# State space stage: segment sums from two rounded parts, backward sources on ScalarE

## The diff under test

The decays `dtA` are split into a part rounded to float32r (`dtA hi`) and the rest (`dtA lo`). `segments` sums both parts with float32r matmuls, 8 per chunk in place of 4 float32 ones. `rf` and `rb` get a part dimension and one buffer each. GpSimd makes both parts of `rf` in two products; `rb` moves from VectorE to ScalarE, in 16 products (2 parts, 8 heads) of 128x128 per chunk. `sources` now waits for the segments of the chunk just before it.

```diff
-        rf = [m.sb(f"rf{s}", [P, HEADS, P]) for s in range(2)]
-        rb = [m.sb(f"rb{s}", [P, HEADS, P]) for s in range(2)]
+        rf = m.sb("rf", [P, 2, HEADS, P], F32R)
+        rb = m.sb("rb", [P, 2, HEADS, P], F32R)
+        triR = m.sb("triR", [P, 2, P], F32R)
+        dtAs = [m.sb(f"dtA{n}", [P, NT, NDT], F32R) for n in ("hi", "lo")]
...
             def segments(t, s):
-                pe.wait_ge(rf_ready, t + 1)
+                pe.wait_ge(rf_ready, 2 * t + 2)
...
-                    pe.matmul(seg[:, hs, :], tri[:, GT, :], rf[s][:, hs, :], start=True, stop=False)
-                    mm = pe.matmul(seg[:, hs, :], tri[:, LT, :], rb[s][:, hs, :], start=False, stop=True)
+                    for d, r in ((0, rf), (1, rb)):
+                        for part in range(2):
+                            mm = pe.matmul(seg[:, hs, :], triR[:, d, :], r[:, part, hs, :],
+                                           start=(d + part == 0), stop=(d + part == 2))
...
# ScalarE
+            def sources(t, s):
+                act.wait_ge(seg_mm, t + 2)
+                for part, of in enumerate(dtAs):
+                    for h in range(HEADS):
+                        out = act.mul(rb[:, part, h, :], tri[:, GE, :], of[:, bass.ds(t, 1), HEADS + h].bitcast(F32))
+                out.then_inc(rb_ready, 1)
...
                 if ahead >= 1:
                     tokens(t + 1, 1 - s)
                     exponent(t + 1, 1 - s)
+                if ahead == 2:
+                    sources(t + 2, s)
...
+            for n, tr in enumerate((GT, LT)):
+                act.copy(triR[:, n, :], tri[:, tr, :])
+            act.wait_ge(tables, 5)
+            sources(0, 0)
             tokens(0, 0)
             exponent(0, 0)
+            sources(1, 1)
...
# GpSimd
             def sources(t, s):
-                pool.wait_ge(seg_mm, t + 1)
-                a = dtA[:, bass.ds(t, 1), 0:HEADS].rearrange("p t h -> p (t h)").unsqueeze(2).broadcast_to([P, HEADS, P])
-                pool.tensor_tensor(rf[s][:], a, tri[:, LE:LE + 1, :].broadcast_to([P, HEADS, P]), ALU.mult).then_inc(rf_ready, 1)
+                pool.wait_ge(seg_mm, t + 2)
+                for part, of in enumerate(dtAs):
+                    a = of[:, bass.ds(t, 1), 0:HEADS].bitcast(F32).rearrange("p t h -> p (t h)").unsqueeze(2).broadcast_to([P, HEADS, P])
+                    pool.tensor_tensor(rf[:, part], a, tri[:, LE:LE + 1, :].broadcast_to([P, HEADS, P]), ALU.mult).then_inc(rf_ready, 1)
...
# VectorE
+            dve.tensor_copy(dtAs[0][:], dtA[:]).then_inc(tables, 1)
+            dve.wait_ge(tables, 4)
+            dve.tensor_tensor(dtAs[1][:], dtA[:], dtAs[0][:].bitcast(F32), ALU.subtract).then_inc(tables, 1)
...
-            def sources(t, s):
-                dve.wait_ge(seg_mm, t + 1)
-                dve.tensor_tensor(rb[s][:], over(dtA[:, bass.ds(t, 1), HEADS:], [P, HEADS, P]),
-                                  tri[:, GE:GE + 1, :].broadcast_to([P, HEADS, P]), ALU.mult).then_inc(rb_ready, 1)
```

More of the change, by code:

```diff
@@ L1007, in _ @@
             pool.wait_ge(const_in, 80)
-            pool.wait_ge(tables, 3)
+            pool.wait_ge(tables, 5)
             def sources(t, s):
-                pool.wait_ge(seg_mm, t + 1)
-                a = dtA[:, bass.ds(t, 1), 0:HEADS].rearrange("p t h -> p (t h)").unsqueeze(2).broadcast_to([P, HEADS, P])
-                pool.tensor_tensor(rf[s][:], a, tri[:, LE:LE + 1, :].broadcast_to([P, HEADS, P]), ALU.mult).then_inc(rf_ready, 1)
+                pool.wait_ge(seg_mm, t + 2)
+                for part, of in enumerate(dtAs):
+                    a = of[:, bass.ds(t, 1), 0:HEADS].bitcast(F32).rearrange("p t h -> p (t h)").unsqueeze(2).broadcast_to([P, HEADS, P])
+                    pool.tensor_tensor(rf[:, part], a, tri[:, LE:LE + 1, :].broadcast_to([P, HEADS, P]), ALU.mult).then_inc(rf_ready, 1)
             def body(t, tt, s, ahead):
@@ L1104, in body @@
                     dve.tensor_tensor(xdt[s][:, d], xtok[s][:], a, ALU.mult).then_inc(xdt_ready, 1)
-                if ahead == 2:
-                    sources(t + 2, s)
                 if ahead >= 1:
@@ L1131, in _ @@
             dve.wait_ge(sf_zero, 1)
-            sources(0, 0)
-            sources(1, 1)
             mask_cb(0, 0)
```

## What the kernel has to compute

```python
a_cs = jnp.cumsum(dtc * A.reshape(g, r), axis=2)
diff = a_cs[:, :, :, None] - a_cs[:, :, None, :]
tri = jnp.tril(jnp.ones((CHUNK, CHUNK), dtype=bool))[:, :, None, None]
Lm = jnp.exp(jnp.where(tri, diff, -jnp.inf))
cb = jnp.einsum('bclgn,bcsgn->bclsg', Cc, Bc)
y_diag = jnp.einsum('bclsgr,bcsgrp->bclgrp', cb[..., None] * Lm, xdt)
```

## Where the time went without the edit

| | us |
|---|---|
| median of three runs (3811.43 to 3818.25) | 3817.47 |
| the profiled execution, its time | 3811.89 |
| its span | 3810.1 |
| busy in the span: TensorE, VectorE, ScalarE, GpSimd | 3494.3, 2418.0, 1824.8, 443.2 |
| stretch 690 to 762 (72 us): TensorE, VectorE, ScalarE, GpSimd busy | 63.5, 61.5, 12.3, 29.7 |
| stretch 762 to 835 (73 us): the same | 66.6, 66.3, 14.2, 30.5 |
| ScalarE, one 128x256 copy to `btok`, mean | 0.378 |
| ScalarE, one 128x512 copy to `xtok`, mean | 0.585 |
| segment matmuls of one chunk, first start to the next work's start | 762.14 to 765.58 |
| starts of the psy addition (L1120) in three chunks that follow each other | 702.13, 718.36, 731.49 |

### Profiler output for the unedited kernel

One profiled execution on the slowest core, in us unless ns is written; L12 is line 12 of the kernel. 1 busy time (PEld: TensorE's weight loads), 2 busy tenths in 40 slices (PEclk: granted clock), 3 DMA queues, 4 the chain that ended last, 5 costly groups with the idle time before them and its releaser, 6 DMA issues. The chain is left out here.

```text
span 3810.1 us, 62111 instructions
## 1 busy us (share of the span) xinstructions
PE 3494.3 (92%) x20180; PEld 3089.1 (81%) x20180; DVE 2418.0 (63%) x3972; ACT 1824.8 (48%) x3108; POOL 443.2 (12%) x399
## 2 busy tenths in 40 slices
PE   8999698785980899999999999999999999999993
PEld 6888687563540889899898998998989989899993
DVE  6421166785558667667676676766767667577674
ACT  3222265110110556556565565655656556556564
POOL 0010153432330000000000000000000000000002
PEclk9999899786995899999999999999999999999996
DMA  4221333113220777777777777777777777777775
GB/s 160 78 67 65 74 88 90 35 31 110 98 87 13 240 231 234 238 236 229 235 237 227 235 231 234 235 231 232 229 237 235 227 233 234 223 236 222 237 236 185
DMA packets 238842, 688.84 MB, mean 181 GB/s; under 512 B 52608, under 2 KB 68768, under 8 KB 238400
## 3 DMA queue, kind: packets, MB, share of 16 engines
q1 hardware_dynamic: 222240, 628.47, 51.4%
q0 software_dynamic: 15552, 54.72, 5.3%
q10 hardware_dynamic: 864, 3.15, 0.2%
HBM read 635.81 MB, written 50.43 MB: 180 GB/s over the span
## 5 line engine op out<-in xcount | busy, mean ns | idle before, releaser
L1723 PE MATMUL moe_gu<-moe_xgT,moe_whi 128*128 128x384 f32 x5632 | 1626.1, 362 | 7.1 <-issue 3.5
L1855 DVE TENSOR_TENSOR moe_wlo<-moe_raw,moe_whi 128x1024 fp32r<-128x1024 f32 x1056 | 1290.0, 1223 | 480.2 <-ACT moe_whi L1809 476.8
L1724 PE MATMUL moe_gu<-moe_xgT,moe_wlo 128*128 128x192 f32 x5632 | 1410.5, 250 | 0.0
L1809 ACT CAST moe_whi<-moe_raw 128x1024 fp32r<-128x1024 f32 x1056 | 1106.0, 1048 | 484.2 <-PE moe_dnp L1739 389.1
L1724 PEld LDWEIGHTS moe_gu<-moe_xgT,moe_wlo 128*128 128x128 f32 x5632 | 1078.9, 192 | 0.4
L1723 PEld LDWEIGHTS moe_gu<-moe_xgT,moe_whi 128*128 128x128 f32 x5632 | 1060.5, 188 | 12.3 <-issue 4.8
L1816 ACT COPY moe_part<-moe_gu 128x384 f32<-128x384 f32 x352 | 168.7, 479 | 449.0 <-PE moe_gu L1724 437.5
L1861 DVE TENSOR_TENSOR moe_guv<-moe_gu,moe_part 128x384 f32<-128x384 f32 x352 | 196.2, 557 | 282.9 <-ACT moe_part L1816 281.3
L1688 POOL DMA_INDIRECT tmp_acc<-moe_og_s,moe_srow_s x16 | 25.8, 1614 | 2263.2 <-ACT moe_og_s L1841 2263.2
L1735 PE MATMUL moe_dns<-moe_whi,moe_hid 128*128 128x512 f32 x704 | 275.9, 392 | 0.0
L1738 PE MATMUL moe_dnp<-moe_whi,moe_hid 128*128 128x512 f32 x704 | 275.6, 392 | 0.0
(11 more groups left out here) (258 smaller groups left out, 4117.2 us busy)
## 6 DMA issues: line engine op xcount, KB each, us to landing
moe_raw<-in_w_ffn SPq DMA_DIRECT2D x1056, 512.0 KB, 3.9
prj_wraw<-in_w_in SPq DMA_DIRECT2D x12, 1024.0 KB, 5.3
att_raw<-tmp_qkT SPq DMA_DIRECT2D x32, 384.0 KB, 6.9
prj_share<-in_xT SPq DMA_DIRECT2D x6, 1024.0 KB, 10.4
tmp_qkT<-prj_share POOLq DMA_DIRECT2D x24, 256.0 KB, 2.7
ssd_xb<-tmp_xbc SPq DMA_DIRECT2D x12, 512.0 KB, 3.9
mix_xr<-in_x SPq DMA_DIRECT2D x12, 512.0 KB, 3.7
tmp_h<-mix_h POOLq DMA_DIRECT2D x12, 512.0 KB, 3.0
```

The source lines that it names most:

```text
L1723: pe.matmul(out[:, a, 0:2 * CAP], whi[c][:, j, :], x, start=(j == 0), stop=False)
L1724: mm = pe.matmul(out[:, a, 0:CAP], wlo[c][:, j, :], x[:, 0:CAP], start=False, stop=(j == KD - 1))
L1809: act.copy(whi[c][:], raw[c][:]).then_inc(hi_done, 1)
L1855: dve.tensor_tensor(wlo[c][:], raw[c][:], whi[c][:].bitcast(F32), ALU.subtract).then_inc(lo_done, 1)
```

## Expected

The prediction took each chunk's chain of VectorE's W and xdt products, then y matmuls, as the bound, stretched by GpSimd. It summed 3817.5 + 24 = 3841 us, range 3824 to 3858.

## On the chip

Slower: a run takes 0.53% more time than it did.

The changed kernel takes 3833.89 us (median of five runs, 3828.84 to 3840.43) against 3812.51 us for the kernel before, now also a median of five (3810.35 to 3818.25), a ratio of 1.0053 with a 95% interval of 1.0036 to 1.0069: slower by about 20 us. The profiled execution took 3840.43 us (span 3838.4), at the top of that range; the one before took 3811.89 us.

What follows compares the result with a forecast made beforehand.

Steps and rivals of the forecast that it cites:

- the GpSimd term: In VectorE's W-to-xdt chain: second rf product adds 1.9 to 2.4 us per chunk, 21 to 26 us over eleven chunks.
- the clock: TensorE's y matmuls: some y runs may get the low clock, a few us more.
- the start: Start of the stage: costs about 1 us.
- the segments always end early: Next chunk's segment matmuls end just after the first W starts, so rf begins there, inside VectorE's chain.
- Faster segment matmuls end no wait there: TensorE before the y matmuls: it idles 12.2 us in all waiting for xdt, so faster segment matmuls end no wait.
- only lengthen TensorE's wait for xdt: Segment matmuls fall from 3.4 to about 1.7 us per chunk, which only makes TensorE wait longer for xdt.
- ScalarE: Sixteen ScalarE products, 4 to 5 us per chunk, fit into its idle time.
- VectorE's 1.2 us rb product: Its removal from VectorE was given no gain, since it ran under the y matmuls.

## Afterwards

### Why the prediction came out as it did

In each chunk VectorE makes two W and three xdt products, TensorE then does the 16 small y matmuls of W and xdt into `psy`, and VectorE adds `psy` up. The chain is the time from the first W product to the first y matmul, the y part that from there to the addition. `rf` and `rb` are the sources of the segment matmuls.

**The total.** Forecast were 3841 us, 24 us slower; measured 3833.89, about 20 us slower (ratio 1.0053). The time lies in the range, but the sum met it with two terms that were off in opposite directions, so that it is close is in part luck. About 5 of the 7 us between the two times come from the kernel before, forecast from a median of 3817.5 us and now at 3812.51. The sum was also not complete: its 24 us are the middle of the GpSimd term alone (21 to 26), and the clock ("a few us more") and the start (1 us) were named but not added.

**Main cause, as measured.** TensorE stands idle longer before the y matmuls, for xdt 27.2 us in place of 12.2, and does more of them at 1.2 GHz: the y part grew by 14.4 us in the stage, more than the chain (8.6). It has two sources. GpSimd's second rf product lies between VectorE's W and xdt products; with the second product, that of the low part, cut to an eighth the cost fell from 0.53% to 0.18%. And the float32r segment matmuls end sooner, so TensorE comes to the wait sooner; with only the matmuls changed, and GpSimd and VectorE as before, the kernel was 0.28% slower (about 8 us).

**GpSimd inside VectorE's chain: the mechanism was right, its count of chunks wrong.** The prediction said that GpSimd and VectorE take turns, that rf would now start just after the first W, and that this costs 1.9 to 2.4 us in each of eleven chunks, 21 to 26 us. Where it happened in full, the time from the first W to the y matmuls went from 7.7 to 9.4 us, 1.7 us more. But it happened in full in only three chunks after the first (first W at 708.62, 774.19 and 835.94), and the chain's whole growth was 8.6 us, 3.3 of it in the first chunk, where ScalarE and not GpSimd held TensorE up. The step that failed is the assumption that the segments always end early. After a y run at the low clock TensorE begins the segments at the low clock too, GpSimd is released late, both W products run unheld (2.4 us), and the chain is back at 7.7 us (726.76, 792.43, 808.76) or less (6.0 at 824.49). The last two chunks make no rf, and their chains are 6.0 and 4.3 us in both kernels. The Trainium skill, "GPSIMD Engine Reference", section Specifications, says that GpSimd's SBUF interfaces are shared with VectorE, with contention for VectorE instructions of two SBUF inputs. The trace agrees: two W products take 2.35 us alone and 4.05 us beside rf, and an operation of VectorE that reads PSUM (`pso`, 0.69 us at 701.87) keeps its time beside an rf product (701.44 to 703.34).

**The clock: seen, but mis-sized.** The prediction gave it "a few us more". It is the largest term of the profiled executions: the part from the first y matmul to its addition grew from 56.6 to 71.1 us, 14.4 us, with eight chunks over 4.5 us in place of five (a y part is 3.8 to 3.9 us all at 2.4 GHz, 7.1 to 7.2 all at 1.2, and between where the clock falls within it). The granted clock of 702 to 852 fell from 0.87 to 0.75. The Trainium skill, "TensorE: Matmul & The Clock Gate", section "HAM oscillation — how this bites in real kernels", describes this pattern, a loop whose short bursts of matmuls each begin at half the clock after a wait (there for a DMA); the trace agrees where 5.5 us of idle time stand before a y run of 7.1 us, at a granted clock of 0.50 from its start. With waits of 2.2 us (the kernel before) and 3.8 us (only the matmuls changed) a y run began at the high clock and fell within its first 2.7 us (granted 0.54 and 0.61 there).

**"Faster segment matmuls end no wait there", and "only lengthen TensorE's wait for xdt".** True as to the wait, wrong as to the price. Doing them alone cost 0.28%, with the same 7.7 us chain and a y part of 66.6 in place of 56.6 us. Doing each of them twice in the changed kernel brought the time back to 1.0003 of before: more TensorE work, 20 us less time. That kernel gains on both sides, since long segments also hold rf back until the W products are done; so this run alone does not tell what the clock is worth.

**When rf starts may matter as much as that it is made twice.** With one wait more, so that GpSimd begins rf only after both W products, the changed kernel came to 1.0033 of before (1.0018 to 1.0049), about what the matmuls cost alone, with all its products kept. But four of its ten runs took as long as the changed kernel (1.0036 to 1.0069), and the intervals overlap. With rf made twice in the old order and the old matmuls the kernel was 0.59% slower, and in its profile 2.9 of the 20.8 us come from a later start.

**ScalarE.** Forecast 4 to 5 us per chunk in idle time; measured 4.87 us (two groups of eight in 2.44 and 2.43 us), and TensorE waited for it once, 3.1 us in the first chunk, where `rb`, now with one buffer, could be begun only after the first segments. The 4.5 us of idle time before the very first segments (686.07) ended as ScalarE's first rb did (685.97). It was not tried alone. **VectorE's 1.2 us rb product** ran under the y matmuls and its removal ended no wait, as forecast: VectorE's idle time before the psy additions grew instead, from 18.0 to 40.7 us. **The start** cost more than the 1 us forecast: the first psy addition came 4.9 us later (702.13 to 707.07), of which 1.4 were there before the stage's matmuls, and most of the rest is the first chunk's chain, 11.6 in place of 8.3 us, by that wait for ScalarE.

**What stays open.** The halves were parted by runs whose intervals are about 0.1 to 0.2% wide on each side, and they are coupled: with TensorE's wait filled by three constant matmuls the y part shrank by 10.9 us and the chain grew by 7.5. Made alone, rf twice and the shorter matmuls cost 0.59% and 0.28%, more together than the 0.53% of both at once. No single split of the 20 us between GpSimd and clock holds for every order of the work.

### What to carry to other kernels

Where TensorE waits for another engine in each turn of a loop, making its matmuls shorter can make the kernel slower: look at the granted clock and at the idle time ahead of the next run before counting the saving as harmless. Work added on GpSimd was not free here beside VectorE's products of two SBUF inputs (4.05 us for two in place of 2.35); ask which event releases it, since a buffer freed early can start it at the worst moment, and try a wait that puts it behind the critical products (here 1.0033 in place of 1.0053, not clear of the noise). Add up a loop chunk by chunk: the mean here mixes 7.7 with 9.4 us chains, and y parts of 3.8 with 7.2 us, each of which bears on the other.

### What the runs showed of the hardware

- The same 32 records of the y matmuls took 3.7 us or 7.1 us, by the clock at which they were met. In the changed kernel a run at the low clock followed 5.5 us of idle time; with the wait filled, 2.9 us after 2.7 us of matmuls; with only the matmuls changed, a run of 6.6 us followed 3.8 us. The idle time just before does not set it alone: y runs after 2.0 to 2.2 us of it took from 5.1 us (changed kernel with segment matmuls twice) to 6.9 us (before).
- The low clock can shorten a chain: it delays the semaphore that releases a competing engine. In the changed kernel, after y parts of 7.2 and 7.1 us the next chain took 7.7 us (726.76, 792.43, 808.76), after y parts of 3.8 to 3.9 us 9.4 us (708.62, 774.19, 835.94).
- A 128x128 product on ScalarE (float32 in, float32r out) shows 390 ns in the changed kernel's trace, but eight in a row take 2.44 us, 0.31 us each.
- A GpSimd product of 128x1024 took 1.9 us alone with float32 or float32r output alike.
